# A low-rank product moved to raw fp32 inputs, four column groups of the array and spare columns of branch banks

## The edit

The norm weights go into the low-rank weights on GpSimd, and the product takes `x_raw` in fp32. The weights sit in 32 columns, of which 16 are zero. The tokens are cut into four parts of 262 columns (the last overlaps), each for its own group of 32 array columns, in two halves of 131 columns; the results stand in columns 348 to 478 of banks 3 and 4. Blocks 0 and 1 are done in place of the second fill, blocks 2 to 7 behind the sums. Some work of ScalarE and VectorE changes places.

```diff
-FILL = (5, 3)
+FILL = 5
+LQ = 262
+LQ_AT = (0, LQ, 2 * LQ, T - LQ)
-        low = new("low_rank_split", 2 * RANK * KB, F32R)
+        low = new("low_rank_weighted", 2 * RANK * KB)
-        low_out = [b[0:2 * RANK, 0:NW] for b in (b7, b6, banks[:, 0])]
+        low_out = banks[:, 3:5, NW:NW + LQ // 2]
@@ sync
-                if k == 3:
+                if k == 1:
                     sp.dma_start(raw[SLOT[U_LOW]][:, 0:KB * RANK], I["w"][U_LOW][:, 0:KB * RANK]).then_inc(w_loaded[SLOT[U_LOW]], 16)
@@ gpsimd
             gate_weights_load(0)
+            nc.gpsimd.memset(low, 0.0).then_inc(low_ready, 1)
+            pool.wait_ge(*loaded(U_LOW))
+            pool.wait_ge(g1_loaded, 16)
+            pool.wait_ge(low_ready, 1)
+            nc.gpsimd.tensor_tensor(hd(low, KB)[:, :, 0:RANK], hd(raw[SLOT[U_LOW]][:, 0:KB * RANK], KB),
+                                    prm[:, 0:KB].unsqueeze(2).broadcast_to([P, KB, RANK]), ALU.mult)\
+                .then_inc(unit_done[SLOT[U_LOW]], 1)
@@ tensor
-                    if j == 2 and k == 0 and n == 0:
-                        pe.wait_ge(glr_done, 3)
+                    if j == 2 and k == 0 and n == 1:
+                        pe.wait_ge(ext_done, 1)
+            def low_rank(blocks):
+                for k in blocks:
+                    if k == 0:
+                        pe.wait_ge(*done(U_LOW))
+                        for x0 in x0_loaded:
+                            pe.wait_ge(x0, 16)
+                    else:
+                        pe.wait_ge(x_loaded[k], 16)
+                    for i in range(2):
+                        for n in range(4):
+                            c = LQ_AT[n] + i * LQ // 2
+                            ins = mm(low_out[32 * n:32 * n + 32, i], blk(low, k, 2 * RANK), xr[k][:, c:c + LQ // 2],
+                                     start=False, stop=k == KB - 1, tile_position=(0, 32 * n), skip_group_check=True)
+                    ins.then_inc(low_mm, 1)
             rg_main(1, 1)
-            fill(FILL[1])
+            low_rank((0, 1))
             pe.wait_ge(*done(u_rg(0)))
...
-            def low_rank(n, k):
-                c, o = slice(k * T + n * NW, k * T + (n + 1) * NW), low_out[n]
-                mm(o, blk(low, k, 2 * RANK), XH[:, c], start=k == 0, stop=False)
-                ins = mm(o, blk(low, k, 2 * RANK), XL[:, c], start=False, stop=k == KB - 1)
-                if k == KB - 1:
-                    ins.then_inc(low_mm, 1)
-            pe.wait_ge(*done(U_LOW))
             pe.wait_ge(sum_done, KB)
...
-            pe.wait_ge(ln_done, 2)
-            for k in range(KB):
-                low_rank(0, k)
-            pe.wait_ge(ln_done, 3)
-            for k in range(KB):
-                low_rank(1, k)
-            pe.wait_ge(ext_done, 1)
-            for k in range(KB):
-                low_rank(2, k)
+            low_rank(range(2, KB))
             def token_sums():
-                pe.wait_ge(glr_done, 3)
+                pe.wait_ge(ln_done, 3)
...
-                    if k == (4 if j == 2 else 1):
+                    if k == (5 if j == 2 else 1):
                         zg(j - 2)
@@ scalar (the copy of the rounded low-rank weights is gone)
             wk_hi_part(0)
-            wk_hi_part(1)
+            rg_hi(2)
...
             a(rbc, rbc, ACT.Exp, scale=-0.5).then_inc(r_done, 1)
-            rg_hi(2)
+            wk_hi_part(1)
             def conv_start(j):
                 act.wait_ge(ext_done, 2 * j + 2)
+                act.wait_ge(low_mm, min(j + 2, KB))
...
-            act.wait_ge(glr_done, 3)
+            act.wait_ge(glr_done, 5)
@@ vector (the rest of the low-rank weights is gone)
             wk_lo(0)
-            wk_lo(1)
+            rg_lo(2)
+            dve.wait_ge(low_mm, 1)
             dve.wait_ge(xl_done, KB + 2)
...
             def low_rank():
-                dve.wait_ge(low_mm, 2)
-                for n in range(2):
-                    c = slice(n * NW, (n + 1) * NW)
-                    v.tensor_tensor(glr_raw[:, c], low_out[n], rbc[0:2 * RANK, c], ALU.mult).then_inc(glr_done, 1)
-                dve.wait_ge(low_mm, 3)
-                c = slice(2 * NW, T)
-                v.tensor_tensor(glr_raw[:, c], low_out[2], rbc[0:2 * RANK, c], ALU.mult).then_inc(glr_done, 1)
+                dve.wait_ge(low_mm, KB)
+                half = LQ // 2
+                for n, c in enumerate(LQ_AT[:3]):
+                    r = slice(32 * n, 32 * n + 32)
+                    v.tensor_tensor(hd(glr_raw[:, c:c + LQ], 2), low_out[r], hd(rbc[r, c:c + LQ], 2), ALU.mult).then_inc(glr_done, 1)
+                for i in range(2):
+                    c = max(LQ_AT[3] + i * half, 3 * LQ)
+                    o = c - LQ_AT[3] - i * half
+                    v.tensor_tensor(glr_raw[:, c:c + half - o], low_out[96:128, i, o:half], rbc[96:128, c:c + half - o], ALU.mult)\
+                        .then_inc(glr_done, 1)
             evacuate(0)
-            rg_lo(2)
+            low_rank()
             conv(0, (0, 1))
-            low_rank()
+            low_rank_lo()
             conv(0, (2,))
+            wk_lo(1)
             evacuate(1)
             token_factors()
-            low_rank_lo()
             wk_lo(2)
             conv(1)
```

More of the change, by code:

```diff
@@ L295, in build @@
         set_v, set_a, der_done = sem("set_v"), sem("set_a"), sem("der_done")
-        rgw_hi, low_hi, wk_hi, xh_done, xl_done = (sem(n) for n in (
-            "rgw_hi", "low_hi", "wk_hi", "xh_done", "xl_done"))
+        rgw_hi, low_ready, wk_hi, xh_done, xl_done = (sem(n) for n in (
+            "rgw_hi", "low_ready", "wk_hi", "xh_done", "xl_done"))
         sq_done, sum_done, sum_mm, ln_done, r_done = (sem(n) for n in ("sq_done", "sum_done", "sum_mm", "ln_done", "r_done"))
@@ L615, in fill @@
                     mm(b6[:, 0:NW], ones_r, XH[:, 0:NW], start=True, stop=True)
-            fill(FILL[0])
+            fill(FILL)
             pe.wait_ge(xl_done, 4)
@@ L990, in _ @@
                     tail_part(1)
-                if k == 3:
-                    act.wait_ge(*loaded(U_LOW))
-                    a(hd(low, KB)[:, :, 0:RANK], hd(raw[SLOT[U_LOW]][:, 0:KB * RANK], KB), ACT.Copy).then_inc(low_hi, 1)
             def wk_hi_part(i):
@@ L1349, in _ @@
                     v.tensor_tensor(rbc, rbc, sq[k % 2], ALU.add).then_inc(sum_done, 1)
[L1350 to L1353, removed]
             def wk_lo(n):
```

## What the kernel has to compute

```python
xn = _rmsnorm(x, p['norm1_g'])                    # x * rsqrt(mean(x*x) + eps) * g
z = jnp.einsum('btd,de->bte', xn, p['w_in'])
rg_x, rg_y, q, k, v, g_lr, g_out, m_a, m_b = jnp.split(z, split_points, axis=-1)
xc, new_rg_buf = _causal_dwconv(rg_x, rg_buf, p['rg_conv_w'], p['rg_conv_b'])
...
zg = jnp.einsum('btr,rk->btk', g_lr, p['gla_w_gate']) + p['gla_b_gate']
log_alpha = (jax.nn.log_sigmoid(zg.astype(f32)) / GLA_TAU).reshape(B, T, GLA_HEADS, GLA_DK)
```

## The kernel as it stood

| | before |
|---|---|
| time, median of 3 | 538.64 us |
| profiled execution: its own time, span of the slowest core | 536.93 us, 535.3 us |
| TensorE busy | 518.8 us, 97% of the span |
| VectorE, ScalarE, GpSimd busy | 275.8, 268.1, 33.8 us |
| granted TensorE clock, first of 40 slices, next slices | 0.8, 0.9 or more |
| chain of waits that ended last, by engine | TensorE 76%, VectorE 8%, ScalarE 7%, issue 5% |
| low-rank products | 48, from 38.8 us on |

### Its profile

The page is one execution under the profiler, slowest core; times in us unless marked ns, Lnnn a source line. Parts: engine busy times, 40 slices in busy tenths (PEclk is TensorE's granted clock), DMA queues, the critical chain, the costliest instruction groups (busy, mean ns, idle before and its releaser), DMA issues.

```text
span 535.3 us, 10561 instructions; the slowest of 8 cores (531.7 to 535.3 us)
## 1 busy us (share of the span) xinstructions
PE 518.8 (97%) x3641; PEld 474.1 (89%) x3641; DVE 275.8 (52%) x534; ACT 268.1 (50%) x436; POOL 33.8 (6%) x51
## 2 busy tenths in 40 slices
PE   6999999999999999999999999999999999999995
PEld 5988798898897788888777999999999999999994
DVE  3969757877767869492423424011225555552101
ACT  4956398898788899732124213000226555552000
POOL 0283200000000111000000000000000000000000
PEclk8999999999999998999999999999999999999998
DMA  7933411011010496333244448999988989999981
GB/s 222 306 123 119 126 42 46 2 45 45 1 51 6 118 321 210 134 42 118 80 158 132 167 139 253 299 293 294 294 272 270 294 292 294 291 296 294 296 278 66
DMA packets 27236, 95.38 MB, mean 178 GB/s; under 512 B 3352, under 2 KB 4184, under 8 KB 27184
## 3 DMA queue, kind: packets, MB, share of 16 engines
q1 hardware_dynamic: 24480, 86.41, 51.1%
q0 software_dynamic: 2272, 7.43, 4.5%
q10 hardware_dynamic: 432, 0.87, 0.5%
HBM read 93.02 MB, written 1.71 MB: 177 GB/s over the span
## 4 chain that ended last, share of the span: by engine, by line
PE 76%; DVE 8%; ACT 7%; issue 5%; DMA 1%; DVEq 0%; ACTq 0%; SPq 0%
PE banks L707 44%; PE banks L507 7%; PE banks L509 7%; PE banks L508 7%; PE banks L829 3%; DVE rg_xc L1382 2%; DVE rg_mult L1507 2%; PE banks L530 1%; DMA x_raw<-in_x 1%; ACT rg_xc L1020 1%; PE banks L852 1%; DVE rg_i_b L1500 1%; DVE rg_mult L1477 1%; ACT rg_mult L1118 1%; PE banks L826 1%
## 5 line engine op out<-in xcount | busy, mean ns | idle before, releaser
L707 PE MATMUL banks<-xn,w_raw 128*128 128x131 f32 x768 | 86.8, 274 | 0.0
L707 PEld LDWEIGHTS banks<-xn,w_raw 128*128 128x128 f32 x768 | 86.7, 189 | 0.0
L707 PE MATMUL banks<-xn_own,w_raw 128*128 128x131 f32 (+1 forms) x640 | 83.5, 282 | 0.4 <-ACT gla_q L1055 0.4
L707 PEld LDWEIGHTS banks<-xn_own,w_raw 128*128 128x128 f32 x640 | 79.1, 193 | 4.2 <-issue 2.9
L507 PE MATMUL banks<-x_hi,w_hi 128*128 128x348 f32 x192 | 63.0, 328 | 3.5 <-DVE x_lo L1331 3.5
L508 PE MATMUL banks<-x_lo,w_hi 128*128 128x348 f32 x192 | 62.4, 325 | 0.0
L509 PE MATMUL banks<-x_hi,w_lo 128*128 128x348 f32 x192 | 62.4, 325 | 0.0
L707 PE MATMUL banks<-ffn_act,w_raw 128*128 128x129 f32 x384 | 44.0, 274 | 0.0
L707 PEld LDWEIGHTS banks<-ffn_act,w_raw 128*128 128x128 f32 x384 | 43.5, 191 | 0.0
L507 PEld LDWEIGHTS banks<-x_hi,w_hi 128*128 128x128 f32 x192 | 36.8, 191 | 5.3 <-issue 4.6
L1382 DVE SCALAR_TENSOR_TENSOR rg_xc<-rg_ext,params,rg_xc 128x1044 f32<-128x1044 f32 x24 | 31.3, 1305 | 15.6 <-ACT rg_xc L1020 14.0
(11 more groups left out here) (293 smaller groups left out, 928.6 us busy)
## 6 DMA issues: line engine op xcount, KB each, us to landing
w_raw<-in_w SPq DMA_DIRECT2D x154, 512.0 KB, 5.5
x_raw<-in_x SPq DMA_DIRECT2D x7, 522.0 KB, 11.2
x_tokens<-in_x_tokens POOLq DMA_DIRECT2D x7, 512.0 KB, 8.4
w_raw<-in_w SPq DMA_DIRECT2D x2, 384.0 KB, 8.4
xn_own<-in_x_own ACTq DMA_DIRECT2D x1, 592.0 KB, 3.7
x_own<-in_x_own POOLq DMA_DIRECT2D x1, 592.0 KB, 5.4
x_raw<-in_x SPq DMA_DIRECT2D x3, 174.0 KB, 5.0
rg_gate_weights<-in_rg_gates POOLq DMA_DIRECT2D x8, 64.0 KB, 2.1
```

The costliest lines, as they stand in the source:

```text
L707: ins = mm(out, blk(raw[s], k, P), rhs(k), start=first and k == 0, stop=last and k == KB - 1)
```

## Expected

TensorE sets the pace at the change, and VectorE's chain ends last before the steady stage. Terms: 4.3 - 0.8 + 0.5 = 4 us slower, later stages unchanged, 542.6 us; range 537.5 to 547 us.

## Timing with the edit

The kernel now needs 1.7% more time.

The changed kernel takes 547.21 us (median; 546.48 to 548.42) against 538.19 us beside it, ratio 1.0173 (95% interval 1.0156 to 1.0190): 9.0 us slower. Some executions of either kernel are longer by some per cent, with a lower clock on the cores of one die: the ratios leave them out, the medians do not, and by the ratio the change costs 9.3 us. Its profiled execution took 546.76 us, the span of the slowest core was 545.1 us (core 5; before 535.3 us, core 6).

A forecast was written before the change was run, and what follows sets the result against it.

The forecast's parts named there:

- The wait for GpSimd's weights: Blocks 0 and 1, early on TensorE, need GpSimd's weights, ready at 22.0 us: a wait of 3.6 us, 4.3 us lost.
- The clock: Two idle stretches of TensorE may cost some more time through the lower clock: 0.5 us added.
- the forecast for weights that are ready in time: If GpSimd is ready in time with the low-rank weights, the kernel ends near 537 us.
- the three things named that would make it 2% slower: Idle stretches halve the clock 5 us each, column groups do not overlap, late blocks delay VectorE: about 550 us, chance 0.06.
- The gain on TensorE: Without the old low-rank product behind the sums, the third branch could begin near 41.5 us, 4.9 us earlier.
- Little of it reaches the end: VectorE's chain from the eviction to the first key product does the same work; only short waits go, 0.8 us.

## Afterwards

### Why the prediction was right in direction and too small by half

Main cause: the first two blocks of the low-rank product stand in the middle of TensorE's gapless work and need weights that GpSimd multiplies too late. TensorE stood still for 7.3 us on the slowest core (4.8 to 7.3 us on all). With GpSimd's multiply ahead of its wait for x and its loads, and nothing else changed, the ratio fell from 1.0173 to 1.0044; with the two blocks behind the sums and GpSimd as late as ever, it was 1.0038. The rest, 0.4% or some 2 us, is the low clock behind a second idle stretch: with the multiply ahead and products that nobody reads in that stretch, the ratio was 0.9991 (0.9973 to 1.0009).

- **The wait for GpSimd's weights: the mechanism was right, the term too small.** This is the step that failed most. Forecast were weights at 22.0 us, a wait of 3.6 us and 4.3 us lost. The wait was 7.3 us, the loss 7.8 us. The 3.7 us between the waits: 1.8 us because block 4 of x, for which GpSimd waits first, came at 20.48 us there and not at the 18.70 us of one core before; 0.9 us because TensorE came to the wait sooner (17.5 instead of 18.4 us); 0.5 us because clearing and multiplying took 1.9 us up to GpSimd's next instruction (the multiply 1.48 us on this core, 0.47 to 1.19 us on the others); 0.5 us from there to TensorE's start. The forecast took one core's arrival as everyone's. It varied from 17.62 to 20.70 us over the cores before, without harm there; once it stands ahead of TensorE's work, the two latest cores set the time (first issue at 20.48 and 21.07 us, both with the longest span, 545.1 us).

- **The clock: named, and sized far too low.** Forecast were 0.5 us for two idle stretches. Both came: the second, foreseen at 55 to 59 us, at 64.4 to 68.8 us, behind a delay of 9 us. Behind 7.3 us of idle time the granted clock was 0.55 from 24 to 30 us, and the next nine products were 0.27 to 0.45 us apart instead of 0.16 us: 1.3 us. The two low-rank blocks took 1.9 us at that clock, and 1.0 us with the wait removed. Behind the second idle stretch of 4.4 us the clock was 0.50 from 68 to 72 us, and from the first key product to the first gate product it took 4.6 us instead of 2.9 us. That is 3.9 us, 0.9 us of them in the 7.8 us above; filling both waits with products that nobody reads gave 3.7 us back (ratio 1.0105). In part for the same reason the forecast for weights that are ready in time, near 537 us and so under the time before, did not hold: with GpSimd's multiply ahead the ratio was 1.0044. Of the three things named that would make it 2% slower, one came true, the half clock for some 5 us behind each stretch; the column groups did overlap, and VectorE did not wait for the late blocks. The Trainium skill, "TensorE: Matmul & The Clock Gate", section "What's actually happening", lists two states of the array's clock, half and full; the trace agrees, with 0.50 from 68 to 72 us and 1.00 from 30 to 44 us.

- **The gain on TensorE: right.** Forecast were 4.9 us less from the sums to the third branch; it was 4.8 us (10.4 us before, 5.6 us after). The four column groups do work at once: 96 instructions of 131 columns took 2.92 us, 30 ns each, while instructions of 131 columns on the full width run at 113 ns (86.8 us for 768, in the kernel before). The Trainium skill, "TensorE: Matmul & The Clock Gate", section "Why this matters for your kernels", has small products placed in distinct column groups and gives 2.38 times for three of them; here it is 113/30, 3.7 times for four.

- **Little of it reaches the end: right.** Forecast were 0.8 us, since the first key product waits for VectorE's chain, from the eviction of the first branch to the last key weights, and this does the same work. The key product gained 0.5 us against the eviction (20.8 instead of 21.3 us). Waits of 0.37 and 0.65 us went from the chain, but its work was not quite the same: the low-rank evictions, five in place of three, took 1.9 us, 1.3 us before. With the wait and the second low clock both taken away, the third branch still began 4.8 us sooner behind the sums than in the kernel before, and yet the ratio was 0.9991 (0.9973 to 1.0009). When one block of key weights was split ahead of the eviction as well, the first key product came 1.1 us sooner behind the eviction (19.8 us), ratio 0.9979 (0.9959 to 0.9999). So that product goes with VectorE, not with TensorE's earlier start; that the end of the kernel gains as much from a shorter chain is not shown.

The sum as measured: 7.8 us (stop and low-rank blocks), 1.3 us (clock), -0.5 us (chain), 1.7 us (clock), which is 10.3 us at the first gate product; 9.8 us at the end of the span and 9.0 us in the medians. Forecast were 4 us, and the range ended at 547.0 us, 0.2 us short of the result. The steps that failed are the sizes of two terms: the loss at the wait for GpSimd's weights, 4.3 us forecast and 7.8 us measured, and the low clock, 0.5 us forecast and 3.0 us measured beside those 7.8 us.

### What to carry to other kernels

Work moved into a gapless stretch of the busiest engine takes over every arrival that its inputs stand behind: read the helper engine's queue down to the transfer that it waits for, on all cores, and reckon with the latest. An idle stretch of TensorE costs its length where the work behind it waits for nothing else, as at the first wait; at the second, where VectorE set the pace, its length cost nothing. Either one, of 4.4 to 7.3 us, cost 1.4 to 2.5 us by the clock behind it on the eight cores of the changed kernel. Removing work from TensorE ahead of a chain of another engine brought no more here than that chain gave way (0.5 us of 4.8 us).

### What the runs showed of the hardware that was not expected

Two subtractions of 128x1024 on GpSimd (4.77 us) held up VectorE by more than they relieved it: a copy of 128x3 took 1.11 us and a 128x7 product 2.20 us, 0.17 us each in the kernel before. The Trainium skill, "SBUF — State Buffer", section "Who interferes with whom", has the ports that GpSimd and VectorE share taken as an exclusive lock, and a VectorE instruction with two inputs in SBUF contend with a GpSimd instruction that reads SBUF. The trace agrees: the 128x7 product ended at 53.2 us, when GpSimd's second subtraction did.

The multiply of 128x128 on GpSimd took 0.47 to 1.48 us on the eight cores of the changed kernel, the same instruction each time.
